# An encoder layer on eight cores: raw token rows kept, other first transfers, sums of squares in quarters

## What was changed

ScalarE runs a one-element copy of zeros before it waits for the first transfer. The first four token rows go to a buffer of their own (`x_first`), so that VectorE no longer squares them and `h_low` of these rows waits for no square; ScalarE squares them at units 4 and 5. Chunk 2 is fetched ahead of token pairs 2 and 3, chunk 6 ahead of pairs 6 and 7. The sums of squares are made in four reductions of 128 tokens instead of three of 256, 128 and 128, after the splits for units 16, 17, 22 and 23. The means are taken before unit 21 instead of 19, and the key rows leave PSUM at unit 22. TensorE starts with six instead of four matmuls on zeros.

```diff
-WARM_UP = 4
+WARM_UP = 6
+FIRST = 4
+        x_first, e = place("x_first", [P, FIRST, S], F32, o)
+        def tokens(j):
+            return x_first[:, j, :] if j < FIRST else x_raw[:, j, :]
-        X_SUM, X_STATS = {12: (0, S // 2), 13: (S // 2, 3 * S // 4), 18: (3 * S // 4, S)}, 19
+        X_SQUARE = {4: 0, 5: 1}
+        X_SUM, X_STATS = {u: (P * n, P * (n + 1)) for n, u in enumerate((12, 13, 18, 19))}, 21
+        K_OUT = 22
...
-            for c in range(2):
+            for c in range(3):
                 fetch(c)
-            for pairs, chunks in (((2, 3), (2, 3, 4)), ((4, 5), (5,)), ((6, 7), (6,))):
+            for pairs, chunks in (((2, 3), (3, 4)), ((4, 5), (5, 6)), ((6, 7), ())):
...
+            act.wait_ge(zeros_ready, 1)
+            activate(std[:, 0, 0:1], bias[:, 0:1], ACT.Copy).then_inc(tables_ready, 1)
             act.wait_ge(gain_in, 16)
             x_high(0)
...
                 split_high(u + LEAD)
+                if u in X_SQUARE:
+                    x_square_first(X_SQUARE[u])
...
+                if u == K_OUT:
+                    act.wait_ge(root_ready[N_X], 1)
+                    act.wait_ge(unit_done, 2 * plan.index(("k", 0, 3, 6)) + 2)
+                    for blk in range(KEYS):
+                        activate(k_rows[:, blk, :], acc[:, blk, :], ACT.Copy, scale=token_scale(blk)
+                                 ).then_inc(k_rows_ready, 1)
...
             def x_low(j):
-                if j < 4:
-                    dve.wait_ge(x_squared_first, j // 2 + 1)
-                else:
-                    dve.wait_ge(x_squared, j // 2 - 1)
+                if j >= FIRST:
+                    dve.wait_ge(x_squared, squares_before(j // 2))
...
             for pair in range(2):
-                v.tensor_tensor(x_sq[:, at, :], x_raw[:, at, :], x_raw[:, at, :], ALU.mult).then_inc(x_squared_first, 1)
                 x_low(2 * pair)
                 x_low(2 * pair + 1)
```

More of the change, by code:

```diff
@@ L255, in hybrid_encoder_layer @@
         v_high, o = place("v_high", [P, KEYS, NCOL], F32R, r)
+        x_first, e = place("x_first", [P, FIRST, S], F32, o)
         v_low, o = place("v_low", [P, KEYS, NCOL], F32R, o)
+        assert e <= o
         gate_sig, e = place("gate_sigmoid", [P, NCOL], F32, r)
@@ L315, in hybrid_encoder_layer @@
         x_in = [sem(f"x_in{k}") for k in range(DT // 2)]
-        first_in, last_in, x_squared_first, zeros_ready = (sem(n) for n in (
-            "first_in", "last_in", "x_squared_first", "zeros_ready"))
+        first_in, last_in, tables_ready, zeros_ready = (sem(n) for n in (
+            "first_in", "last_in", "tables_ready", "zeros_ready"))
         w_arrived = [sem(f"w_arrived{k}") for k in range(SLOTS)]
@@ L429, in fetch_x @@
                 at = slice(2 * pair, 2 * pair + 2)
-                sp.dma_start(x_raw[:, at, :], x_t[:, at, :]).then_inc(x_in[pair], 16)
+                rows = x_first[:, at, :] if at.stop <= FIRST else x_raw[:, at, :]
+                sp.dma_start(rows, x_t[:, at, :]).then_inc(x_in[pair], 16)
             sp.dma_start(par[:, 0:P_G2], params[:, 0:P_G2]).then_inc(gain_in, 16)
             fetch_x(0)
-            for c in range(2):
+            for c in range(3):
                 fetch(c)
-            for pairs, chunks in (((2, 3), (2, 3, 4)), ((4, 5), (5,)), ((6, 7), (6,))):
+            for pairs, chunks in (((2, 3), (3, 4)), ((4, 5), (5, 6)), ((6, 7), ())):
                 for pair in pairs:
@@ L482, in x_high, with x_square_first @@
                 for j in (2 * pair, 2 * pair + 1):
-                    activate(h_high[:, j, :], x_raw[:, j, :], ACT.Copy, scale=param(P_G1 + j)).then_inc(h_high_ready, 1)
-                if pair >= 2:
+                    activate(h_high[:, j, :], tokens(j), ACT.Copy, scale=param(P_G1 + j)).then_inc(h_high_ready, 1)
+                if 2 * pair >= FIRST:
                     activate(x_sq[:, at, :], x_raw[:, at, :], ACT.Square).then_inc(x_squared, 1)
+            def x_square_first(pair):
+                at = slice(2 * pair, 2 * pair + 2)
+                activate(x_sq[:, at, :], x_first[:, at, :], ACT.Square).then_inc(x_squared, 1)
             def take_root(n, rows, width):
@@ L653, in _ @@
                     take_root(N_LN, QROWS, 1)
-                if stage in ("k", "v") and kg == 3 and u % 2 == 1:
-                    if stage == "k" and i == 0:
-                        act.wait_ge(root_ready[N_X], 1)
+                if u == K_OUT:
[4 more added lines that the diff above has]
+                                 ).then_inc(k_rows_ready, 1)
+                if stage in ("k", "v") and kg == 3 and u % 2 == 1 and (stage, i) != ("k", 0):
                     if stage == "k" and i == 1:
@@ L727, in split_low, with squares_before @@
                                 w_high[:, u % SPLITS, :].bitcast(F32), ALU.subtract).then_inc(w_low_ready, 1)
+            def squares_before(pair):
+                return pair - 1 + sum(u < X_SPLIT[pair] for u in X_SQUARE)
             def x_low(j):
                 dve.wait_ge(h_high_ready, j + 1)
-                if j < 4:
-                    dve.wait_ge(x_squared_first, j // 2 + 1)
-                else:
-                    dve.wait_ge(x_squared, j // 2 - 1)
-                v.scalar_tensor_tensor(out=h_low[:, j, :], in0=x_raw[:, j, :], scalar=param(P_G1 + j),
+                if j >= FIRST:
+                    dve.wait_ge(x_squared, squares_before(j // 2))
+                v.scalar_tensor_tensor(out=h_low[:, j, :], in0=tokens(j), scalar=param(P_G1 + j),
                                        in1=h_high[:, j, :].bitcast(F32), op0=ALU.mult, op1=ALU.subtract
@@ L874, in _ @@
             for pair in range(2):
-                at = slice(2 * pair, 2 * pair + 2)
-                dve.wait_ge(x_in[pair], 16)
-                v.tensor_tensor(x_sq[:, at, :], x_raw[:, at, :], x_raw[:, at, :], ALU.mult).then_inc(x_squared_first, 1)
                 x_low(2 * pair)
@@ L893, in _ @@
                     cols = slice(*X_SUM[u])
-                    dve.wait_ge(x_squared, DT // 2 - 2)
-                    dve.wait_ge(x_squared_first, 2)
+                    dve.wait_ge(x_squared, DT // 2)
                     v.tensor_reduce(x_sums[:, cols], x_sq[:, :, cols].rearrange("p t n -> p n t"), AXIS.X, ALU.add
```

## The program it belongs to

```python
h = rmsnorm(x, norm1_g)            # x (512, 2048); mean of squares over 2048 channels
u = h @ w_in                       # w_in (2048, 5120)
a_out = conformer_conv_group(u[..., :2*CONV_CH], ...)     # value | gate
b_out = dilated_attention_group(u[..., 2*CONV_CH:], ...)  # q | k | v
x = x + concat([a_out, b_out]) @ w_out
x = x + conv_ffn(rmsnorm(x, norm2_g), w_up, ..., w_down)
```

## Baseline

| what | number |
|---|---|
| timed runs, slowest core | 724.65 us |
| profiled execution, slowest core (core 6): span, mean clock | 732.1 us, 0.950 |
| the same execution, core 1: span, mean clock | 724.2 us, 0.985 |
| spans of all cores | 715.1 to 732.1 us |
| busy on core 6: TensorE, VectorE, ScalarE | 693.4, 598.4, 554.6 us |
| core 1, 420 to 520 us: TensorE busy, DMA share, rate | 98.55 of 100 us, 1.00, 340 GB/s |
| core 1, first matmul on weights | about 12 us |

### Its profile

One profiled execution on the slowest core, in us unless ns is written; L12 is line 12 of the kernel. 1 busy time (PEld: TensorE's weight loads), 2 busy tenths in 40 slices (PEclk: granted clock), 3 DMA queues, 4 the chain that ended last, 5 costly groups with the idle time before them and its releaser, 6 DMA issues.

```text
span 732.1 us, 8452 instructions; the slowest of 8 cores (715.1 to 732.1 us)
## 1 busy us (share of the span) xinstructions
PE 693.4 (95%) x3002; PEld 471.6 (64%) x3002; DVE 598.4 (82%) x845; ACT 554.6 (76%) x873; POOL 0.2 (0%) x4
## 2 busy tenths in 40 slices
PE   6999999999999999999998999999998888889887
PEld 4777778877777888765555666666655555545554
DVE  4769558878887754589989999999988888888996
ACT  4863466778776664577998999999977888778875
POOL 0000000000000000000000000000000000000000
PEclk9888788888999999999999999999999999999989
DMA  8994444463643367999999999999999999999993
GB/s 227 322 339 159 154 173 172 173 227 118 224 178 136 139 217 258 319 346 345 341 343 331 341 342 341 338 334 344 341 333 346 329 345 341 340 342 325 347 340 131
DMA packets 29383, 203.91 MB, mean 279 GB/s; under 512 B 3419, under 2 KB 3419, under 8 KB 5467
## 3 DMA queue, kind: packets, MB, share of 16 engines
q1 hardware_dynamic: 29341, 203.37, 81.6%
HBM read 202.83 MB, written 0.52 MB: 278 GB/s over the span
## 4 chain that ended last, share of the span: by engine, by line
PE 43%; DMA 28%; DVE 19%; ACT 6%; issue 3%; SPq 1%; ACTq 0%; DVEq 0%
DMA w_raw<-w_up_dram 18%; DVE w_low L726 14%; PE acc L1022 8%; PE acc L1024 8%; PE acc L1023 8%; DMA w_raw<-w_in_dram 5%; DMA w_raw<-w_down_dram 4%; PE side L1022 4%; PE side L1024 4%; PE side L1023 4%; ACT w_high L459 4%; PE acc L1238 2%; DVE x_sums L896 1%; DVE up_conv L865 1%; ACT up_conv L459 1%
## 5 line engine op out<-in xcount | busy, mean ns | idle before, releaser
L726 DVE TENSOR_TENSOR w_low<-w_raw,w_high 128x1024 fp32r<-128x1024 f32 x376 | 444.4, 1221 | 98.3 <-ACT w_high L459 95.9
L459 ACT ACTIVATE w_high<-w_raw 128x1024 fp32r<-128x1024 f32 x376 | 385.8, 1061 | 113.1 <-PE acc L1024 45.3
L1022 PE MATMUL side<-w_high,h_high 128*66 128x512 f32 (+1 forms) x448 | 181.4, 405 | 11.1 <-DVE w_low L726 10.9
L1023 PE MATMUL side<-w_low,h_high 128*66 128x512 f32 (+1 forms) x448 | 178.8, 399 | 0.0
L1024 PE MATMUL side<-w_high,h_low 128*66 128x512 f32 (+1 forms) x448 | 178.6, 399 | 0.0
L1022 PE MATMUL acc<-w_high,h_high 128*128 128x512 f32 x256 | 107.5, 420 | 5.0 <-DVE w_low L726 5.0
L1024 PE MATMUL acc<-w_high,h_low 128*128 128x512 f32 x256 | 106.3, 415 | 0.0
L1023 PE MATMUL acc<-w_low,h_high 128*128 128x512 f32 x256 | 106.2, 415 | 0.0
L1022 PEld LDWEIGHTS side<-w_high,h_high 128*66 128x66 f32 (+1 forms) x448 | 64.3, 144 | 62.2 <-DVE w_low L726 27.2
L1024 PEld LDWEIGHTS side<-w_high,h_low 128*66 128x66 f32 (+1 forms) x448 | 64.3, 144 | 41.4
L1023 PEld LDWEIGHTS side<-w_low,h_high 128*66 128x66 f32 (+1 forms) x448 | 64.4, 144 | 35.7
(11 more groups left out here) (125 smaller groups left out, 478.2 us busy)
## 6 DMA issues: line engine op xcount, KB each, us to landing
w_raw<-w_up_dram SPq DMA_DIRECT2D x88, 1024.0 KB, 32.3
w_raw<-w_down_dram SPq DMA_DIRECT2D x43, 1024.0 KB, 32.5
w_raw<-w_in_dram SPq DMA_DIRECT2D x39, 1024.0 KB, 6.5
w_raw<-w_out_dram SPq DMA_DIRECT2D x16, 1024.0 KB, 8.3
x_raw<-x_t_dram SPq DMA_DIRECT2D x8, 512.0 KB, 16.2
w_raw<-w_in_dram SPq DMA_DIRECT2D x2, 512.0 KB, 8.2
w_raw<-w_down_dram SPq DMA_DIRECT2D x2, 512.0 KB, 30.6
constants<-consts_dram SPq DMA_DIRECT2D x1, 610.5 KB, 16.3
```

The lines of the kernel that those rows point to most:

```text
L459: return nc.scalar.activation(*args, **kwargs)
L726: v.tensor_tensor(w_low[:, u % SPLITS, :], raw(u // 2)[:, HALF * half:HALF * (half + 1)], w_high[:, u % SPLITS, :].bitcast(F32), ALU.subtr ...
L1022: mm(bank, high(j), wh, start=first and j == 0, stop=False)
L1023: mm(bank, high(j), wl, start=False, stop=False)
```

## Forecast, written ahead of the run

VectorE was taken to hold TensorE up in the first 90 us, the weight stream to limit the last 400 us. With the start counted as nothing, 724.65 - 4.7 gave about 720.0 us, between 716.5 and 723.5.

## On the chip

The kernel needs nearly the same time, 0.39% less.

The change makes the kernel faster: the time is 0.9961 of that of before, with a 95% interval of 0.9951 to 0.9971. On 723.6 us (median of 20 runs of before) that is 2.8 us, with 2.1 to 3.5 by the interval. The profiled execution of the changed kernel took 720.22 us; its cores have spans of 712.0 to 718.4 us.

The account below looks back on a forecast made before the run.

Parts of the forecast that it names:

- The start: Before the first matmul: table load and squares leave its path, worth about 1.3 us, counted as nothing.
- VectorE holds TensorE up at two places: First 90 us: reductions of 7.53 and 3.69 us delay units 17 and 18; the means wait another 2.5 us.
- the late token rows make TensorE wait early: Token rows behind a chunk land about 3 us later, delaying weight splits; TensorE should wait at units 5 and 11.
- this costs nothing: Waits at units 5 and 11 counted as nothing, because the reductions limit TensorE after that anyway.
- The hidden slack: Early waits at units 5 and 11 were to vanish behind the later limit that the reductions set on TensorE.
- the forecast gain of 3.8 us: With quarters the first reduction shrinks to about 3.7 us, so the split for unit 18 ends about 3.8 us earlier.
- The sum: Unit 21 starts some 4.7 us earlier; the start adds nothing; nearly all of 4.7 us reaches the end.
- a new wait of TensorE for it: Before unit 21 TensorE waits for the fourth quarter, ending near 79 us, with units 19 and 20 already done.
- everything moves forward to the end: Behind 100 us, busy TensorE and then the weight stream simply move forward; nearly all of 4.7 us reaches the end.
- The way to the slower side: Late token rows and added squares delay splits ahead of the first reduction about 6 us: 726 us; slower has chance 0.08.

## Afterwards

### Why the prediction was right, and where a step of it failed

The time fell to 0.9961 of that of before (2.8 us), where 4.7 us were forecast. The main cause is the sums of squares: with four reductions of a quarter of the tokens each, the later means and the later exit of the key rows alone, cores at full clock (a mean granted clock of 0.98 or more) finish 7.0 us before those of the kernel before on the same chip (717.2 to 710.2 us). The new order of the first transfers takes 2.8 us of that back (713.4 us with it, 710.6 without, on one chip). The start (first activation on zeros, own buffer for the first rows, new transfer order, six matmuls on zeros), taken without the sums, changes the span by +0.5 us, which is nothing. A unit is 0.5 MB of weights.

**That VectorE holds TensorE up at two places was right.** The forecast named the long reduction ahead of units 17 and 18 and the wait for the means. Later means alone gave 2.5 us, which leaves 4.5 us for the quarters; these were not run alone.

**That the late token rows make TensorE wait early was right; that this costs nothing was the step that failed.** The forecast named units 5 and 11 for these waits, and said that the reductions limit TensorE after that anyway, so that unit 18 starts 3.8 us earlier. With the change units 4 and 5 together wait 3.1 us and unit 11 waits 2.1 us (mean of four cores); with the transfer order of before, on the same cores of the same chip, 1.9 and 0.6 us, so that the order accounts for about 2.6 us of waits. In the changed kernel TensorE reaches unit 12 at 50.9 us instead of 47.7, and no core waits for a split or a sum between 52 and 90 us. Unit 18 starts at 67.8 us, as before (67.7): the quarters had taken the old limit away, and the late token rows had put another in its place. The hidden slack was a slack against the very wait that the same change removes. With the transfer order of before, unit 18 starts at 63.7 us (four cores of another chip), and the forecast gain of 3.8 us is there.

**The sum came near because two errors cancelled, which is luck.** The forecast had 4.7 us from the sums and nothing from the start. The sums alone gave 7.0 us and the new order cost 2.8, which leaves 4.2. The forecast let the last quarter end near 79 us, with a new wait of TensorE for it, and unit 21 start 4.7 us earlier than before behind it. The 4.7 us do not come out of the rows that it used: on core 1 unit 21 started at 88.8 us before, 4.7 us earlier is 84.1, and the means' matmuls fill only 2.1 us of the 5 between. Measured on core 1, the last quarter ended at 80.6 us, no wait for it came, since TensorE came late itself, and unit 21 started at 82.3 us. What had been sized too small is the stretch from unit 18 to unit 20: it shrank from 16.3 to 10.9 us, more than the wait for the means (0.9 to 2.5 us on full-clock cores) that had been reckoned. The rest is the means' matmuls, 1.3 to 2.1 us, which moved behind unit 20, and the clock, which the forecast had left out. The windows of core 1 before show the granted clock of TensorE, the third number from the right, at 1.00 behind the wait of 3.11 us at unit 18, and at 0.50 behind that of 2.48 us for the means; core 4 before (the last of the three lines) has 0.62 behind the wait of 3.15 us at unit 18:

```profile
70.00:74.00 4.00, 4.00 (x19) 3.32 (x18) 4.00 (x5) 0.00 (x0) 0.00 (x0) 1.00 0.43 115
78.00:81.00 3.00, 3.00 (x12) 2.71 (x13) 1.46 (x7) 0.21 (x1) 0.00 (x0) 0.50 0.64 194
68.00:72.00 4.00, 4.00 (x12) 3.14 (x13) 4.00 (x4) 0.00 (x0) 0.00 (x0) 0.62 0.25 64
```

and core 1 after, with no wait in front of it:

```profile
70.00:74.00 4.00, 4.00 (x20) 3.30 (x19) 3.78 (x3) 0.25 (x1) 0.00 (x0) 1.00 0.97 338
78.00:81.00 3.00, 3.00 (x15) 2.30 (x14) 2.64 (x1) 0.92 (x1) 0.00 (x0) 1.00 0.93 336
```

A clock of 0.50 is 1.2 GHz, one of 1.00 is 2.4 GHz. The Trainium skill, "TensorE: Matmul & The Clock Gate", section "HAM oscillation — how this bites in real kernels", says that waits let the clock fall and that the work behind them pays again. These rows agree for the means on core 1 and for unit 18 on core 4, and not for unit 18 on core 1, where the clock stayed at 1.00. The clock also works against the change: behind the wait of 2.42 us at unit 11 core 1 runs at 0.50 from 50 to 52 us.

**That everything moves forward to the end was right for the typical core.** The gain is 4.2 us at unit 24 in the two profiled executions, and 4.2 us in the mean span of cores at full clock on another chip; from 150 to 220 us TensorE is busy for 70.00 of 70 us as before. Measured on the slowest of eight cores it is 2.8 us (2.1 to 3.5). The forecast took its rows from core 1, the latest of the full-clock cores to reach unit 24 (93.0 us, where their mean is 89.6), and in the two profiled executions core 1 gained 93.0 - 86.5 = 6.5 us there. Why the slowest core gains less than the mean was not settled: the core that is slowest at the end of the profiled execution after, core 6, was not the latest at unit 24.

**The start** gave 0.4 us at the first matmul (11.2 to 10.8 us), less than the 1.3 us forecast, and was rightly counted as nothing for the end. On the way it gave more: at unit 2 the change was 1.7 us ahead (24.3 to 22.6 us), since four of eight cores went through units 0 and 1 in 11.0 us, for which all cores of before took 12.6 to 13.9 us (granted clock from 12 to 14 us on core 5: 1.00 after, 0.53 before). By unit 6 the waits at units 4 and 5 had used that up. Which part of the start raised the clock was not run. The way to the slower side, late rows holding up the first reduction by 6 us, did not happen: on the mean of the full-clock cores that reduction starts at 54.4 us, 54.2 before.

The Trainium skill, "VectorE: DVE Perf Modes", section "Rules for kernel authors", calls `tensor_reduce` the slowest operation of VectorE and advises to restructure it on a hot path. The traces agree for the sums of squares and not for every reduction: one of these, of 2048 elements a partition, takes 3.82 us, 1.87 ns an element, a split of 1024 elements 1.22 us, 1.19 ns an element; but the reduction of the key squares, also of 2048 elements, takes 2.28 us, 1.11 ns an element:

```profile
95.44 2.28 DVE L785 TENSOR_REDUCE sums<-k_squares 128x16 f32<-128x2048 f32 x1
```

It sums 128 neighbours to each of 16 results, where the sums of squares add 16 values 2 KB apart to each of 128. Which of the two differences costs the time was not run; laying the squares out otherwise is a way that the change left untried.

### What to carry to other kernels

A wait that a later limit hides is hidden only as long as that limit stands; when one change adds a wait early and removes the limit behind it, add the two up unit by unit instead of dropping the first. A long operation on an engine that also feeds the bottleneck can be cut into pieces, and its consumer moved behind work that is ready: here the pieces gave about 4.5 us and the later consumer 2.5. Take the sizes of waits from several cores: here the same wait for the means was 0.9 us on some cores and 2.5 us on others.

### What the runs showed of the hardware

The granted clock of TensorE fell to 0.50 behind some waits of 2.3 to 3.2 us and not behind others. Core 1 after the change, behind the wait of 2.42 us at unit 11:

```profile
50.00:52.00 2.00, 2.00 (x6) 1.35 (x5) 2.00 (x3) 1.54 (x2) 0.00 (x0) 0.50 0.29 98
52.00:54.00 2.00, 2.00 (x8) 1.59 (x8) 2.00 (x3) 1.06 (x1) 0.00 (x0) 0.79 0.96 336
```

By these lines the wait lost another 2 x 0.5 + 2 x 0.21 = 1.4 us of full clock behind it, as an estimate. In the same execution all six cores that waited at unit 11 for 2.3 to 2.6 us ran at 0.50 for some microseconds behind it; of the six full-clock cores before, four did so behind the wait of 2.4 to 3.2 us at unit 18, and cores 0 and 1 did not.

The reduction that reads its 16 values 2 KB apart took 1.6 times as long per element as the elementwise split (1.87 and 1.19 ns), and 1.7 times as long as a reduction over 128 neighbouring values (1.11 ns).
